# Mixing two attentions from one copy of x, on eight cores

## The chip, the cores and the metric

The kernel runs on all 8 cores of one Trainium2 chip. Each core computes 64 of the 512 tokens; there is no exchange between cores. The metric is the device time in microseconds of the slowest core. Engines are named as in the profile: PE is the matmul engine (TensorE), PEld its weight load, ACT is ScalarE, DVE is VectorE, POOL is GpSimd, SP is SyncE, which here only issues DMAs.

## The reference, cut to what matters

```python
h = _rms(x, norm_g)                      # x: 512 tokens x 2048 features
u = h @ w_in                             # queries, keys, values, forget gates, output gates
oa = _hgrn2_bidir(hq, hi, hf_fwd, hf_bwd, ...)       # gated recurrence, 8 heads, both directions
ya = (_rms(oa) * silu(hgate)) @ w_branch_a
ob = _neighbourhood_attention(q, k, v, na_rpb)       # 8 rows x 64 columns grid, 8 x 16 window
yb = (ob * silu(ngate)) @ w_branch_b
y = sigmoid(m_a) * ya + sigmoid(m_b) * yb
x = x + y @ w_out
x = x + (p @ w_ple) * sigmoid(_rms(x, ple_norm) @ w_ple_gate)
```

Both branches are linear in the values once their weights are known: the recurrence over a block of 64 own tokens is a 512 x 64 matrix per head too. So for each branch the kernel first forms `att.T @ x` (64 own tokens x 2048 features for each of 8 heads; this is "the mix"), and only then multiplies by the value weights `w_in[:, HI]` or `w_in[:, NV]` ("val"). Keys and gates of all 512 tokens are still projected in full.

## The kernel before, in words

**Units.** The program is a list of units, `PLAN`, numbered from 0, which all engines walk in the same order. A unit is one piece of 128 x 1024 float32 (512 KB) of a weight matrix, loaded by one DMA of SP, or one feature tile of x (128 x 512, 256 KB). The kinds are: `("own", g, k)`, a product of the 64 own tokens with tile k of group g; `("z", h, d, half)` and `("key", h, half)`, the forget gates and keys of head h for all tokens; `("x", b, k)`, the mix of branch b (0 the recurrence, 1 the neighbourhood) for feature tile k of 16; `("val", b, k)`, tile k of the values' product. `z`, `key` and `x` units are split into a high and a low part, so that three products of them reach float32 accuracy: ACT writes the high part (`split_hi`, L483), DVE the low part (`split_lo`, L669), and PE waits for it.

**Stages.** Units 0 to 175 are the head stage (`z`, `key` and `own` units interleaved). Then comes the mixing: x(0,0), x(0,1), val(0,0), x(0,2), val(0,1) and so on for branch 0, four small `own` units of the per-layer embedding (PLE) on the way, then the same for branch 1; it ends with unit 243. The last 96 units (244 to 339) are the `own` products of the branch, output and gate matrices ("the tail").

**Order of the work.** Each engine runs its own instructions strictly in program order. The small work of each head stands at a unit number given by the table `AT`: with `scale_keys=after(K1, 4, ...)` DVE scales the keys of head h when it comes to the unit 4 places behind `K1[h]`, the last unit of that head's keys. At one unit number DVE and ACT first split the unit (if it is split), and then do what `AT` puts there, head by head. DVE and ACT usually run some units ahead of PE. Where a step needs PE's result (`scale_keys` waits for unit `K1[h]`), everything behind it on that engine waits too. The units that matter here are:

| unit | what | unit | what |
|---|---|---|---|
| 164, 165 | key(6,0), key(6,1); `K1[6]` is 165 | 171 to 175 | the last five `own` units |
| 166 to 168 | three `own` units | 176 | the first x tile |
| 169, 170 | key(7,0), key(7,1); `K1[7]` is 170 | 207 | x(0,15), the last x tile of branch 0 |

**Buffers.** 33 buffers of 512 KB take the loads: 12 from the start, and 21 that lie over tensors which are no longer used from some unit on (`SPARE`, `SPARE_FROM`). SP issues the loads in order; each waits for the unit that used its buffer before. Four buffers come free only with the last x tile of branch 0, since they lie over that branch's mixing matrix `att_h_hl`.

**The small steps of a head** that are named below: `sigmoids`, `logs`, `far_decays`, `inner_decays`, `square_keys`, `key_norms`, `soft_exp` on ACT; `floor` (L716), `own_keys`, `cumulate` (L730 to L733), `distances` (L746), `level_sides`, `far_sides`, `sum_pairs`, `place_hgrn` (L793), `scale_keys` (L800), `scores`, `soft_norm`, `place_soft` on DVE; `key_squares`, `score`, `inner` (L1105), `far` (L1125, L1128), `fold_pairs` (L1112), `turn_prob` on PE. In `far`, rows of positions are in the order of tokens ("tok"), while keys and the softmax are in the order of grid columns ("col").

Of the kernel before, what the change touches and what calls it, by code (L numbers as in the profile page):

```python
# [38 lines left out]
P = 128  # L39
# [10 lines left out]
TILE_W = P // (S // GRID_W)  # L50
QW = 32
# [18 lines left out]
SPARE = (9, 3, 3, 4, 2)  # L70
# [18 lines left out]
def unit_plan():  # L89
# [18 lines left out]
    for b in range(2):  # L108

        for k in range(KT):  # L110
            plan.append(("x", b, k))
            if k:
                plan.append(("val", b, k - 1))
            if b == 0 and k == 11:
                own(G_PLE, 0, PT)
            if b and k == 0:
                own(G_PLE1, 0, PT)
        plan.append(("val", b, KT - 1))
# [27 lines left out]
def after(units, places, **others):  # L146
# [6 lines left out]
    own_keys=after(O1, 7, h0=6, h1=6, h7=6), logs=after(O1, 9, h0=8, h1=7, h7=8), cumulate=after(O1, 9, h0=8, h1=8, h7=8), distances=after(O1, 10, h0=9, h1=9, h7=9), far_decays=after(O1, 9, h0=12, h1=13, h7=11), inner_decays=after(O1, 11, h0=17, h1=13, h7=9),  # L153
    far_sides=after(O1, 10, h0=LAST[G_HQ] + 9 - O1[0], h1=13, h7=11), level_sides=after(PAIR, -1), inner=after(PAIR, -1, h0=0, h7=1), sum_pairs=after(PAIR, 0, h0=3, h1=2, h7=5),
    fold=after(PAIR, 0, h0=5, h1=2, h7=2), place=after(PAIR, 6, h0=9, h1=5),
# [11 lines left out]
SPLIT = [u for u in range(N_UNITS) if not PLAIN[u]]  # L167
WEIGHTS = np.cumsum([unit[0] != "x" for unit in PLAN]).tolist()
# [3 lines left out]
SPARE_FROM = (max(n for n, unit in enumerate(PLAN) if unit[0] in ("z", "key")), POS["x", 0, 2], POS["x", 0, 2], POS["x", 0, KT - 1], POS["x", 1, KT - 1])  # L172


def raw_plan():


    free = {b: b - RAW for b in range(RAW)} | dict(enumerate((n for n, count in zip(SPARE_FROM, SPARE, strict=True) for _ in range(count)), RAW))
    buffers, uses, before, count = [], [], [], [0] * (RAW + sum(SPARE))
    for u in range(N_UNITS):  # L180
        b = min(free, key=lambda b: (free[b], b))
        buffers.append(b)
        before.append(free[b])
        count[b] += 1
        uses.append(count[b])
        free[b] = u
    return buffers, uses, before
# [5 lines left out]
NORM_VALUES = (3, 3, 4)  # L193
TURN_VALUES = (9, 10)
COPY_O = (12, 12)

MIX_AT = 4
ATT_HALVES = (4, 10)
# [3 lines left out]
BANKS = {g: g % 2 for g in range(G_PLE)} | {G_PLE: 5, G_PLE1: 7, G_A: 0, G_A1: 1, G_B: 2, G_B1: 3, G_OUT: 4, G_OUT1: 5, G_GATE: 6, G_GATE1: 7}  # L202
Z_BANK, K_BANK, SCORE_BANK, INNER_BANK, TURN_BANK = (2, 3), 4, 5, 6, 7
MIX_BANK = (2, 3)
VALUE_BANK = (4, 6)
O_BANK = (7, 5)
# [6 lines left out]
def build_program():  # L213
# [5 lines left out]
    weights = dram("weights", [N_UNITS - 2 * KT, P, GW])  # L219
    x_feat = dram("x_feat", [KT, P, S])  # L220
    x_tok = dram("x_tok", [KT, P, 4, P])
    x_col = dram("x_col", [KT, P, 4, P])
# [10 lines left out]
    with ExitStack() as ctx:  # L233
# [48 lines left out]
        mix_t = sb("mix_t", [P, 2, H, OWN])  # L282
# [13 lines left out]
        with ExitStack() as heads:  # L296
# [5 lines left out]
            far_m = sb("far_m", [P, OTHERS], F32, heads)  # L302
            far_o = sb("far_o", [P, NOTH], F32, heads)
# [4 lines left out]
            own_a = sb("own_a", [P, OWN], F32, heads)  # L308
            att_h = sb("att_h", [P, 4, S], F32, heads)
# [5 lines left out]
        with ExitStack() as loaded:  # L315
# [23 lines left out]
            s_recip p_ready p_turned p_placed att_hi att_lo mix_done  # L339
# [13 lines left out]
        def raw(u):  # L353
            b = RAW_BUF[u]
            for place, n in zip((w_raw, spare_0, spare_1, spare_2, spare_3, spare_4), (RAW, *SPARE), strict=True):
                if b < n:
                    return place[:, b, 0:width(u)]
                b -= n

        def high(u):  # L360
            return w_hl[:, RAW + (ORDER[u] - 1) % HIGH, 0:width(u)]

        def low(u):
            b = RAW_BUF[u]
            for place, n in zip((w_hl, spare_0_low, spare_1_low, spare_2_low, spare_3_low, spare_4_low), (RAW, *SPARE), strict=True):
                if b < n:
                    return place[:, b, 0:width(u)]
                b -= n

        def width(u):  # L370
            return 4 * P if PLAN[u][0] == "x" else GW
# [17 lines left out]


# [25 lines left out]
        def _(sp):  # L416
            def load(u):
# [3 lines left out]
                unit = PLAN[u]  # L421
                if unit[0] == "x":
                    sp.dma_start(raw(u), (x_tok, x_col)[unit[1]][unit[2]].rearrange("p t c -> p (t c)")).then_inc(raw_ready[RAW_BUF[u]], 16)
                else:
                    sp.dma_start(raw(u), weights[WEIGHTS[u] - 1]).then_inc(raw_ready[RAW_BUF[u]], 16)  # L425

# [6 lines left out]
            for u in range(STARTED, N_UNITS):  # L433
                load(u)
# [40 lines left out]
        def _(act):  # L475
# [27 lines left out]
            def sigmoids(h):  # L503
# [6 lines left out]
                A(neg[:, :], sig[:, :], ACT.Sigmoid, scale=-1.0)  # L510
# [7 lines left out]
            def far_decays(h):  # L518
# [3 lines left out]
                A(far_m[:, :], cum_m[:, 0:OTHERS], ACT.Exp)  # L522
                A(far_o[:, :], cum_o[:, 1:NOTH + 1], ACT.Exp)
# [36 lines left out]
            def mix_copy(b, k):  # L560

                act.wait_ge(s["unit_done"], POS["x", b, k] + 1)
                n = KT * b + k
                if n >= 2:
                    act.wait_ge(s["unit_done"], POS["val", (n - 2) // KT, (n - 2) % KT] + 1)
                A(mix_t[:, k % 2], turned(MIX_BANK[k % 2]), ACT.Copy, scale=norm_col(k)).then_inc(s["mix_done"], 1)  # L566

# [33 lines left out]
            for u in range(STARTED, N_UNITS):  # L601
# [31 lines left out]
                if u == K1[H - 1] + ATT_HALVES[0]:  # L633
# [3 lines left out]
                for b in range(2):  # L637
                    for k in range(KT):
                        if u == POS["x", b, k] + MIX_AT:
                            mix_copy(b, k)  # L640
                if u == POS["x", 0, ATT_HALVES[1]] + 1:
                    att_high(1, slice(0, H * QW), [("p_placed", H)])
                if u == LAST[G_OH] + NORM_VALUES[0]:
# [4 lines left out]
                if u == POS["x", 1, TURN_VALUES[0]] + COPY_O[0] - 9:  # L648
                    o_copy(0)
                if u == LAST[G_ON] + COPY_O[1]:  # L650
# [15 lines left out]
        def _(dve):  # L666
# [31 lines left out]
            def norms():  # L698

                dve.wait_ge(s["rstd_ready"], 1)  # L700
                nc.vector.tensor_copy(rstd_col[:, :].rearrange("p (t b c) -> p t b c", t=S // P, c=TILE_W), by_column(rstd[OWN:P, :]))
# [47 lines left out]
            def own_keys(h):  # L749
# [4 lines left out]
                for d, o in enumerate((slice(OTHERS, S), slice(S + NOTH, S + OT0))):  # L754
                    last = TS(own_k[:, d, :], neg[:, o], dir_col(OML, h, d), None, ALU.mult)
# [16 lines left out]
            def far_sides(h):  # L772
                dve.wait_ge(s["far_exp"], h + 1)
                dve.wait_ge(s["q_ready"], 1)
                STT(far_m[:, :], neg[:, 0:OTHERS], dir_col(OML, h, 0), far_m[:, :], ALU.mult, ALU.mult)
                STT(far_o[:, :], neg[:, S:S + NOTH], dir_col(OML, h, 1), far_o[:, :], ALU.mult, ALU.mult)
# [129 lines left out]
            for u in range(STARTED, N_UNITS):  # L906
                if not PLAIN[u]:
                    split_lo(u)
                if u == STARTED:
                    norms()  # L910

                    nc.vector.memset(cum_m[:, 0:1], 0.0)
                    nc.vector.tensor_copy(cum_o[:, NOTH:NOTH + 1], pen[:, OTHERS + NOTH:OTHERS + NOTH + 1]).then_inc(s["cum_zero"], 1)
                if u == K1[0] + 4:
# [3 lines left out]
                    nc.vector.tensor_copy(rstd_own[OWN:P, :], turned(TURN_BANK)[OWN:P, 3:4, 0]).then_inc(s["tok_ready"], 1)  # L918
# [20 lines left out]
                if u == K1[H - 1] + ATT_HALVES[0]:  # L939
# [37 lines left out]
                if u == POS["x", 0, ATT_HALVES[1]] + 1:  # L977
# [37 lines left out]
        def _(pe):  # L1015
# [26 lines left out]
            def mix(u, b, k):  # L1042

                bank = ps[:, MIX_BANK[k % 2], :]
                for t in range(4):
                    if b == 0:
                        o, high, low = bank, att_h_hl[:, 0, t, :], att_h_hl[:, 1, t, :]
                    else:

                        o = bank.rearrange("p (h q) -> p h q", q=OWN)[:, :, QUERY0[t]:QUERY0[t] + QW]  # L1050
                        high, low = (att_n_hl[:, n, t, :].rearrange("p (h q) -> p h q", q=QW) for n in range(2))
                    c = slice(t * P, (t + 1) * P)
                    MM(o, hi(u, c), high, start=t == 0, stop=False, skip_group_check=True)  # L1053
                    MM(o, hi(u, c), low, start=False, stop=False, skip_group_check=True)  # L1054
                    mm = MM(o, lo(u, c), high, start=False, stop=t == 3, skip_group_check=True)  # L1055
                mm.then_inc(s["unit_done"], 1)

            def values(u, b, k):

                for j in range(H // 2):  # L1060
                    for c in range(2):
                        h = H // 2 * c + j
                        mm = MM(ps[c * OWN:(c + 1) * OWN, VALUE_BANK[b], j * P:(j + 1) * P], mix_t[:, k % 2, h], raw(u)[:, h * P:(h + 1) * P],  # L1063
# [44 lines left out]
            def fold_pairs(h):  # L1108

                pe.wait_ge(s["fold_set"], 1)  # L1110
                pe.wait_ge(s["pair_sum"], h + 1)
                MM(ps[OWN:P, TURN_BANK, 3 * OWN:4 * OWN], fold[:, 0:OWN], own_a[:, :], start=True, stop=True).then_inc(s["folded"], 1)  # L1112

            def far(h):

                pe.wait_ge(s["far_ready"], h + 1)
# [228 lines left out]
```

## Time and profile before

| | |
|---|---|
| median of 3 timed runs | 653.74 us (652.78 to 654.75) |
| the profiled execution | 650.63 us |
| its span on the slowest core, core 6 | 649.1 us (all cores 643.4 to 649.1) |
| PE, DVE, ACT busy | 599.9, 238.6, 229.4 us |
| read from HBM by a core | 177.40 MB |
| mean granted clock of PE by core | 0.991 to 0.999 |

The span runs from the first to the last instruction of a core; the 1.5 us between it and the execution's own time lie outside the instructions. All figures below are of core 6 unless another is named.

### The profile page before, as it was taken

The numbers are of one execution on the slowest core, as the hardware profiler recorded it, in microseconds if no ns is written. First come the engines' busy times: TensorE is split into PE (matmuls) and PEld (weight loads), VectorE is DVE, ScalarE is ACT, GpSimd is POOL, SyncE is SP. The second block draws the span as 40 slices with busy tenths as digits, with TensorE's granted clock in tenths as the row PEclk, the third lists the DMA queues.
The fourth block names the chain that finished last, engine by engine and source line by source line (L and its number), as shares of the span: only waits on it lengthen the run. The fifth ranks groups of instructions, "written<-read, shape, count | busy, mean of one in ns | idle before, by whom it ended". The sixth has DMA issues, their size and how long they took to land.

```text
span 649.1 us, 9758 instructions; the slowest of 8 cores (643.4 to 649.1 us)
## 1 busy us (share of the span) xinstructions
PE 599.9 (92%) x3407; PEld 367.9 (57%) x3407; DVE 238.6 (37%) x409; ACT 229.4 (35%) x316; POOL 10.3 (2%) x22
## 2 busy tenths in 40 slices
PE   2999999999999999999999999899989999867764
PEld 1775466666666666666666765677768843211110
DVE  2964147654445345345344455411232202001001
ACT  3954206445245245245245334523244300000001
POOL 1000000000000000000000000000000000000000
PEclk9999999999999999999999999899999999999999
DMA  7997999976876777876876745998989999999995
GB/s 224 342 294 213 337 337 326 325 255 208 268 250 210 272 250 225 279 244 241 260 258 226 253 140 156 339 328 266 316 244 324 340 323 333 341 323 339 331 321 211
DMA packets 52991, 179.62 MB, mean 277 GB/s; under 512 B 6080, under 2 KB 6080, under 8 KB 52944
## 3 DMA queue, kind: packets, MB, share of 16 engines
q1 hardware_dynamic: 51616, 174.64, 81.7%
q0 software_dynamic: 1328, 4.36, 2.2%
q8 instruction: 29, 0.48, 0.3%
q14 instruction: 18, 0.15, 0.1%
HBM read 177.40 MB, written 1.57 MB: 276 GB/s over the span
## 4 chain that ended last, share of the span: by engine, by line
PE 77%; DMA 12%; SPq 6%; issue 2%; ACT 2%; DVE 1%; ACTq 0%; DVEq 0%
PE ps L1025 21%; PE ps L1034 12%; PE ps L1036 11%; PE ps L1035 11%; DMA w_raw<-weights 7%; SPq L425 5%; PE ps L1063 5%; PE ps L1053 4%; PE ps L1054 3%; PE ps L1055 3%; DMA spare<-weights 3%; DMA x_in<-x_feat 2%; PE ps L1125 1%; PE ps L1077 1%; PE ps L1105 1%
## 5 line engine op out<-in xcount | busy, mean ns | idle before, releaser
L1034 PE MATMUL ps<-h_hl,w_hl 128*128 128x512 f32 (+1 forms) x384 | 144.6, 376 | 14.4 <-DVE w_hl L669 12.0
L1036 PE MATMUL ps<-h_hl,w_hl 128*128 128x512 f32 (+1 forms) x384 | 137.8, 359 | 0.0
L1035 PE MATMUL ps<-h_hl,w_hl 128*128 128x512 f32 (+1 forms) x384 | 137.8, 359 | 0.0
L1025 PE MATMUL ps<-w_raw,h_own 128*64 128x512 f32 x512 | 124.6, 601 | 0.0
L1034 PEld LDWEIGHTS ps<-h_hl,w_hl 128*128 128x128 f32 x384 | 73.3, 191 | 56.2 <-issue 46.8
L669 DVE TENSOR_TENSOR w_hl<-w_raw,w_hl 128x1024 fp32r<-128x1024 f32 (+1 forms) x62 | 68.0, 1101 | 56.3 <-ACT w_hl L483 55.9
L483 ACT ACTIVATE w_hl<-w_raw 128x1024 fp32r<-128x1024 f32 (+1 forms) x62 | 58.5, 955 | 70.3 <-DMA w_raw<-weights 60.1
L1036 PEld LDWEIGHTS ps<-h_hl,w_hl 128*128 128x128 f32 x384 | 73.6, 192 | 11.0
L1035 PEld LDWEIGHTS ps<-h_hl,w_hl 128*128 128x128 f32 x384 | 73.7, 192 | 10.3 <-issue 1.0
L1025 PEld LDWEIGHTS ps<-w_raw,h_own 128*64 128x64 f32 x512 | 34.7, 136 | 51.5 <-issue 49.7
L566 ACT ACTIVATE mix_t<-ps,vec 128x512 f32<-128x512 f32 x32 | 22.0, 686 | 65.9 <-PE ps L1055 65.8
L1025 PE MATMUL ps<-spare,x_t 128*64 128x512 f32 x80 | 21.4, 610 | 9.5 <-DMA spare<-weights 9.5
L1053 PE MATMUL ps<-att_h_hl,w_hl 128*128 128x512 f32 x64 | 27.3, 427 | 0.0
L669 DVE TENSOR_TENSOR spare_low<-spare,w_hl 128x512 fp32r<-128x512 f32 x18 | 12.3, 690 | 39.8 <-ACT w_hl L483 39.8
L1025 PE MATMUL ps<-spare,y_t 128*64 128x512 f32 x80 | 20.4, 606 | 6.3 <-DMA spare<-weights 6.1
L1054 PE MATMUL ps<-att_h_hl,w_hl 128*128 128x512 f32 x64 | 25.8, 403 | 0.0
L709 DVE TENSOR_TENSOR sig<-ps,rstd 128x512 f32<-128x512 f32 (+1 forms) x16 | 8.8, 553 | 35.3 <-PE ps L1036 35.3
L1053 PE MATMUL ps<-att_n_hl,w_hl 128*128 128x256 f32 x64 | 19.7, 308 | 1.7 <-DVE spare_low L669 1.7
L1025 PEld LDWEIGHTS ps<-spare,x_t 128*64 128x64 f32 x80 | 4.5, 134 | 25.7 <-issue 25.7
L510 ACT ACT_TABLE_LOAD x7 | 9.0, 1283 | 27.9 <-DVE sig L709 27.9
L1063 PE MATMUL ps<-spare,mix_t 128*64 128x128 f32 x272 | 18.6, 279 | 0.2 <-ACT mix_t L566 0.2
L1054 PE MATMUL ps<-att_n_hl,w_hl 128*128 128x256 f32 x64 | 18.1, 283 | 0.0
(184 smaller groups left out, 656.1 us busy)
## 6 DMA issues: line engine op xcount, KB each, us to landing
w_raw<-weights SPq DMA_DIRECT2D x229, 512.0 KB, 7.1
spare<-weights SPq DMA_DIRECT2D x79, 512.0 KB, 18.1
x_in<-x_feat SPq DMA_DIRECT2D x7, 512.0 KB, 14.7
spare<-x_col SPq DMA_DIRECT2D x10, 256.0 KB, 6.9
w_raw<-x_tok SPq DMA_DIRECT2D x8, 256.0 KB, 7.5
spare<-x_tok SPq DMA_DIRECT2D x8, 256.0 KB, 8.6
w_raw<-x_col SPq DMA_DIRECT2D x6, 256.0 KB, 7.6
both<-bias POOLq DMA_DIRECT2D x8, 128.0 KB, 5.4
```

The lines of the kernel that those rows point to most:

```text
L425: sp.dma_start(raw(u), weights[WEIGHTS[u] - 1]).then_inc(raw_ready[RAW_BUF[u]], 16)
L483: A(high(u), raw(u), ACT.Copy).then_inc(s["hi_done"], 1)
L566: A(mix_t[:, k % 2], turned(MIX_BANK[k % 2]), ACT.Copy, scale=norm_col(k)).then_inc(s["mix_done"], 1)
L669: TT(low(u), raw(u), high(u).bitcast(F32), ALU.subtract).then_inc(s["lo_done"], 1)
L1025: mm = MM(ps[c * OWN:(c + 1) * OWN, BANKS[g], :], side, raw(u)[:, halves(c)], start=first, stop=last)
L1034: MM(out_ps, hi(u, c), h_hl[:, kk, 0, tok], start=kk == 0, stop=False)
L1035: MM(out_ps, hi(u, c), h_low_tiles(kk)[:, tok.start // OWN:, :], start=False, stop=False)
L1036: mm = MM(out_ps, lo(u, c), h_hl[:, kk, 0, tok], start=False, stop=kk == KT - 1)
L1053: MM(o, hi(u, c), high, start=t == 0, stop=False, skip_group_check=True)
L1054: MM(o, hi(u, c), low, start=False, stop=False, skip_group_check=True)
L1055: mm = MM(o, lo(u, c), high, start=False, stop=t == 3, skip_group_check=True)
L1063: mm = MM(ps[c * OWN:(c + 1) * OWN, VALUE_BANK[b], j * P:(j + 1) * P], mix_t[:, k % 2, h], raw(u)[:, h * P:(h + 1) * P], start=k == 0 and ...
```

## The change

Both branches are now mixed from one copy of x whose tokens are in column order, `x_col`, with two feature tiles to a unit. The plan has 8 units `("x", i)` of 512 KB, in place of 32 of 256 KB, and 8 units `("mix", i)` without a load: x(i) mixes branch 0 for tiles 2i and 2i+1, mix(i) mixes branch 1 from the same data, two x units later, and the buffer is released only then (`RELEASE`). The plan is the same up to unit 175. From there it reads x0, val(0,0), val(0,1), x1, val(0,2), val(0,3), x2, mix0, val(0,4), val(0,5), val(1,0), val(1,1), x3, mix1 and so on; the PLE units stand behind val(1,5); then x6, x7 (unit 216), mix5, val(0,14), val(0,15), val(1,10), val(1,11), mix6, two vals, mix7 and two vals. The tail starts at unit 228 and ends with 323. There is one buffer less (32).

So that the recurrence's matrix also comes out in column order, ACT writes `neg`, `far_m` and `far_o` through a permuting pattern, `far` computes four full tiles and four half tiles on the half of the grid columns that is kept, and the own block is added by four products instead of one. The results of branch 1 have banks and copies of their own. The steps of heads 6 and 7 in `AT` have other places.

```diff
-SPARE = (9, 3, 3, 4, 2)
+SPARE = (8, 3, 3, 4, 2)
+LAG = 2
+NX = KT // 2
...
+    for i in range(NX + LAG):
+        if i < NX:
+            plan.append(("x", i))
+        if i >= LAG:
+            plan.append(("mix", i - LAG))
+        for b, n in ((0, i), (1, i - LAG)):
+            if 0 <= n < NX:
+                plan.extend(("val", b, k) for k in (2 * n, 2 * n + 1))
+        if i == NX // 2:
+            own(G_PLE, 0, PT)
+            own(G_PLE1, 0, PT)
...
-    scale_keys=after(K1, 4, h0=3, h1=5, h7=3), square_keys=after(K1, 5, h0=9, h1=7), key_sums=after(ATT, 3, h0=2, h1=4, h7=0), score=after(ATT, 4, h0=2), key_norms=after(ATT, 5, h1=9, h7=9),
-    scores=after(ATT, 8, h0=5, h1=9, h6=10, h7=9), soft_exp=after(ATT, 10, h0=11, h1=11, h6=12), soft_norm=after(ATT, 10, h0=11, h1=9, h6=12),
-    turn_prob=after(ATT, 10, h1=12, h7=14), place_soft=after(ATT, 17, h0=14, h1=14, h7=20),
+    scale_keys=after(K1, 4, h0=3, h1=5, h6=1, h7=2), square_keys=after(K1, 5, h0=9, h1=7, h6=1, h7=3), key_sums=after(ATT, 3, h0=2, h1=4, h6=2, h7=2), score=after(ATT, 4, h0=2, h6=2, h7=2), key_norms=after(ATT, 5, h1=9, h6=2, h7=4),
+    scores=after(ATT, 8, h0=5, h1=9, h6=3, h7=4), soft_exp=after(ATT, 10, h0=11, h1=11, h6=3, h7=5), soft_norm=after(ATT, 10, h0=11, h1=9, h6=4, h7=4),
+    turn_prob=after(ATT, 10, h1=12, h6=9, h7=7), place_soft=after(ATT, 17, h0=14, h1=14, h6=9, h7=8),
...
+RELEASE = [POS["mix", unit[1]] if unit[0] == "x" else n for n, unit in enumerate(PLAN)]
+SPARE_FROM = (max(n for n, unit in enumerate(PLAN) if unit[0] in ("z", "key")), POS["x", 0], POS["x", 0], POS["x", NX - 1], POS["mix", NX - 1])
...
-MIX_BANK = (2, 3)
+MIX_BANK = ((2, 3), (5, 7))
...
+            def mix_copies(b, i):
+                first, mixed, kind = (("h_first", "h_mixed", "x"), ("n_first", "n_mixed", "mix"))[b]
+                for n in range(2):
+                    if n == 0:
+                        act.wait_ge(s[first], i + 1)
+                        if i:
+                            act.wait_ge(s["unit_done"], POS["val", b, 2 * i - 1] + 1)
+                    else:
+                        act.wait_ge(s["unit_done"], POS[kind, i] + 1)
+                    A(mix_t[:, b, n], turned(MIX_BANK[b][n]), ACT.Copy, scale=norm_col(2 * i + n)).then_inc(s[mixed], 1)
...
+                for i in range(NX):
+                    if u == POS["x", i] + 1:
+                        mix_copies(0, i)
...
+                for t in range(4):
+                    mm = MM(ps[OWN:P, TURN_BANK, t * OWN:(t + 1) * OWN], fold_t[:, t, :], own_a[:, :], start=False, stop=True, skip_group_check=True)
...
                 for t in range(4):
-                    n = min(P, OTHERS - t * P)
-                    o = ps[0:n, TURN_BANK, t * OWN:(t + 1) * OWN]
-                    two = t * P >= OT0
-                    mm = MM(o, far_m[:, t * P:t * P + n], far_q[:, 0, :], start=True, stop=not two)
-                    if two:
-                        c = t * P - OT0
-                        mm = MM(o, far_o[:, c:c + n], far_q[:, 1, :], start=False, stop=True)
+                    c = slice(t * OWN, (t + 1) * OWN)
+                    MM(ps[:, TURN_BANK, c], far_m[:, t * P:(t + 1) * P], far_q[:, 0, :], start=t == 0, stop=False, skip_group_check=True)
+                for t in range(4):
+                    c = slice(t * OWN, (t + 1) * OWN)
+                    mm = MM(ps[OWN:P, TURN_BANK, c], far_o[:, t * OWN:(t + 1) * OWN], far_q[:, 1, :], start=False, stop=False, skip_group_check=True)
```

The places of the steps of heads 6 and 7 that move, as unit numbers:

| step | before | after | step | before | after |
|---|---|---|---|---|---|
| scale_keys 6 (DVE) | 169 | 166 | square_keys 6 (ACT) | 170 | 166 |
| key_sums 6, score 6 (PE) | 170, 171 | 169, 169 | key_norms 6 (ACT) | 172 | 169 |
| scores 6, soft_norm 6 (DVE) | 177, 179 | 170, 171 | soft_exp 6 (ACT) | 179 | 170 |
| turn_prob 6 (PE) | 177 | 176 | far_decays 7 (ACT) | 171 | 169 |
| fold 7 (PE) | 172 | 175 | key_sums 7, score 7 (PE) | 172, 176 | 174, 174 |
| scores 7, soft_norm 7 (DVE) | 181, 182 | 176, 176 | soft_exp 7 (ACT) | 182 | 177 |
| turn_prob 7 (PE) | 186 | 179 | place_soft 7 (DVE) | 192 | 180 |

Those of head 7 that do not move are `floor` and `own_keys` (166) and `cumulate` (168) on DVE, and `sigmoids` (167) and `logs` (168) on ACT. `distances` and `level_sides` (DVE, 169), and `inner_decays` (ACT, 169) stay as well.

## Rows read from the trace of the kernel before

**Rows 1.** The page, its table of 40 slices of the span.
```profile
PE   2999999999999999999999999899989999867764
...
DMA  7997999976876777876876745998989999999995
```

**Rows 2.** Stages of core 6: each engine's busy time, PE's clock, DMA share, GB/s.
```profile
357.00:400.00 43.00, 42.41 (x232) 29.61 (x230) 20.51 (x36) 15.12 (x20) 0.00 (x0) 1.00 0.52 169
...
472.40:642.40 170.00, 143.54 (x896) 66.79 (x898) 22.09 (x35) 27.70 (x46) 0.00 (x0) 1.00 0.98 324
```

**Rows 3.** The end of the chain of waits: start, length, what.
```profile
623.88 18.32 DMA spare<-weights
642.34 1.09 PE ps L1025 x4
```

**Rows 4.** SP's issues in order of time: start, length, line, operation, target and source.
```profile
472.47 0.33 SPq L425 DMA_DIRECT2D w_raw<-weights  x1
...
622.79 2.74 SPq L425 DMA_DIRECT2D spare<-weights  x2
```

**Rows 5.** The same of core 4, whose span is 643.4 us.
```profile
468.69 0.33 SPq L425 DMA_DIRECT2D w_raw<-weights  x1
```

**Rows 6.** DVE in order of time, units 165 to 170; in brackets its idle time.
```profile
369.68 0.87 DVE L716 TENSOR_SCALAR sig<-sig,lbw 128x512 f32<-128x512 f32 x2 [2.40 <-ACT sig L511]
...
375.16 1.20 DVE L669 TENSOR_TENSOR w_hl<-w_raw,w_hl 128x1024 fp32r<-128x1024 f32 x1
379.56 0.69 DVE L800 TENSOR_TENSOR k_t<-ps,rstd 128x512 f32<-128x512 f32 x1 [3.20 <-PE ps L1036]
380.17 1.29 DVE L746 TENSOR_TENSOR lev_k<-cum_w 128x128 f32<-128x128 f32 x6
...
385.58 1.22 DVE L669 TENSOR_TENSOR w_hl<-w_raw,w_hl 128x1024 fp32r<-128x1024 f32 x1
```

**Rows 7.** ACT in order of time, the same stretch.
```profile
366.63 1.28 ACT L510 ACT_TABLE_LOAD   x1 [8.96 <-DVE sig L709]
...
384.19 0.61 ACT L536 ACTIVATE k_sq<-k_t 128x512 f32<-128x512 f32 x1
```

**Rows 8.** PE in order of time, around units 166 to 170.
```profile
379.31 2.79 PE L1025 MATMUL ps<-w_raw,h_own 128*64 128x512 f32 x12
382.04 0.50 PE L1034 MATMUL ps<-h_hl,w_hl 128*128 128x512 f32 x1
...
387.72 1.07 PE L1077 MATMUL ps<-k_sq,ones 128*64 128x512 f32 x2
```

**Rows 9.** PE in order of time, the small products of head 7 and the first mixes.
```profile
395.30 0.69 PE L1105 MATMUL ps<-lev_q,lev_k 128*64 128x64 f32 x17
...
396.21 0.88 PE L1125 MATMUL ps<-far_q,far_m 128*128 128x64 f32 x6
...
397.25 0.33 PE L1125 MATMUL ps<-far_q,far_m 128*64 128x64 f32 x2
...
404.77 0.50 PE L1053 MATMUL ps<-att_h_hl,w_hl 128*128 128x512 f32 x1
...
409.72 0.43 PE L1093 MATMUL ps<-ident,both 64*128 64x64 f32 x4 [1.93 <-DVE both L822]
...
418.60 1.09 PE L1063 MATMUL ps<-w_raw,mix_t 128*64 128x128 f32 x16
419.62 0.50 PE L1053 MATMUL ps<-att_h_hl,w_hl 128*128 128x512 f32 x1
...
422.57 1.09 PE L1063 MATMUL ps<-w_raw,mix_t 128*64 128x128 f32 x16
```

**Rows 10.** PE in order of time, two tiles of branch 1.
```profile
482.24 0.39 PE L1053 MATMUL ps<-att_n_hl,w_hl 128*128 128x256 f32 x1
...
483.87 1.09 PE L1063 MATMUL ps<-spare,mix_t 128*64 128x128 f32 x16
```

**Rows 11.** A stretch of core 6, columns as in rows 2.
```profile
410.00:415.00 5.00, 5.00 (x21) 3.69 (x21) 2.37 (x4) 1.05 (x3) 0.00 (x0) 0.66 1.00 324
```

More of the change, by code:

```diff
@@ L180, in raw_plan @@
     for u in range(N_UNITS):
+        if PLAN[u][0] == "mix":
+            for v in (buffers, uses, before):
+                v.append(None)
+            continue
         b = min(free, key=lambda b: (free[b], b))
@@ L301, in build_program @@
             cum_w = sb("cum_w", [P, 2 * (OWN + 2)], F32, heads)
-            far_m = sb("far_m", [P, OTHERS], F32, heads)
-            far_o = sb("far_o", [P, NOTH], F32, heads)
+            far_m = sb("far_m", [P, S], F32, heads)
+            far_o = sb("far_o", [P, OT0], F32, heads)
             far_q = sb("far_q", [P, 2, OWN], F32, heads)
@@ L433, in _ @@
             for u in range(STARTED, N_UNITS):
-                load(u)
+                if PLAN[u][0] != "mix":
+                    load(u)
             for hf in range(2):
@@ L509, in sigmoids @@
                     act.wait_ge(s["ownk_ready"], h)
-                A(neg[:, :], sig[:, :], ACT.Sigmoid, scale=-1.0)
+                A(by_tile(neg, 0, 3 * ROWS // 2), sig[:, :].rearrange("p (b t c) -> p b t c", t=4, c=TILE_W), ACT.Sigmoid, scale=-1.0)
                 A(sig[:, :], sig[:, :], ACT.Sigmoid).then_inc(s["sigs_ready"], 1)
@@ L774, in far_sides @@
                 dve.wait_ge(s["q_ready"], 1)
-                STT(far_m[:, :], neg[:, 0:OTHERS], dir_col(OML, h, 0), far_m[:, :], ALU.mult, ALU.mult)
-                STT(far_o[:, :], neg[:, S:S + NOTH], dir_col(OML, h, 1), far_o[:, :], ALU.mult, ALU.mult)
+                for d, (far, last) in enumerate(((far_m, ROWS - 1), (far_o, ROWS // 2 - 1))):
+                    far = rows_of(far, 0, last)
+                    STT(far, rows_of(neg, d * ROWS, d * ROWS + last), dir_col(OML, h, d), far, ALU.mult, ALU.mult)
                 q = q_t[:, h, :].rearrange("p (a t) -> p a t", a=1).to_broadcast([P, 2, OWN])
@@ L1040, in head_tile, with mix @@
                         sum_squares(SUMS_BEHIND[u, k])
[L1042 to L1056, printed above, removed]
+            def mix(u, b, i):
+                for n in range(2):
+                    bank = ps[:, MIX_BANK[b][n], :]
+                    if i:
+                        pe.wait_ge(s[("h_mixed", "n_mixed")[b]], 2 * i - 1 + n)
+                    for t in range(4):
+                        if b == 0:
+                            o, high, low = bank, att_h_hl[:, 0, t, :], att_h_hl[:, 1, t, :]
+                        else:
+                            o = bank.rearrange("p (h q) -> p h q", q=OWN)[:, :, QUERY0[t]:QUERY0[t] + QW]
+                            high, low = (att_n_hl[:, m, t, :].rearrange("p (h q) -> p h q", q=QW) for m in range(2))
+                        c = slice((4 * n + t) * P, (4 * n + t + 1) * P)
+                        MM(o, hi(u, c), high, start=t == 0, stop=False, skip_group_check=True)
+                        MM(o, hi(u, c), low, start=False, stop=False, skip_group_check=True)
+                        mm = MM(o, lo(u, c), high, start=False, stop=t == 3, skip_group_check=True)
+                    mm.then_inc(s["unit_done" if n else ("h_first", "n_first")[b]], 1)
             def values(u, b, k):
```

170 lines of the change are left out of this document (78 added, 92 removed).

## The prediction

> **What bounds the kernel now.** I read the page first. Its slices show PE busy in nine tenths or more of nearly every slice up to the last quarter, and DMA full from the middle of the span on [rows 1]. So there are two limits, one behind the other, and the question is where one hands over to the other. The stages show it: before the mixing the DMA engines are about half busy, since each load waits for a buffer that PE still uses, and from 472.4 us on they are 98% busy, at 324 GB/s [rows 2]. The chain of waits ends the same way, with a DMA of 18.3 us and only 1.1 us of PE behind it, at 642.34 [rows 3]. The end of the span lies 6.76 us later.
>
> The hand-over has a reason in the code. Unit 207, the last x tile of branch 0, frees four buffers at once, and with unit 207's own that makes loads 234 to 238. SP issues load 234 at 472.47, and the last pair at 622.79 [rows 4]. From there on PE releases buffers faster than the DMA engines fill them. So the end is: **the time of that release, plus the loads behind it, plus 6.76 us**. Behind it are loads 234 to 339, 106 of them, four of them x tiles of half the size, so 104 whole ones in 642.34 - 472.47 = 169.87 us, 1.633 us each with all gaps. Core 4 agrees: its release is 3.8 us earlier and its span 5.7 us shorter, on the same 104 loads [rows 4, 5]. Everything that PE does before the release counts in full, and nothing that it does behind it.
>
> **The loads.** In the new plan the like release is the end of x7, unit 216, which frees four buffers. Loads 243 to 323 are left, 81 whole ones: 81 x 1.633 = 132.3 us, 37.6 us less than before. Before unit 216 the DMA engines are not full: a group of x, mix and four vals frees five buffers in 12.6 us (below), and five loads take 8.2. Behind it they stay full: four loads at 0 us, one more at 3, four by 7, one at 10, two by 12.5, three at 15.5 (the mix units free the x buffers), against one load per 1.63 us. PE still has 17.5 us of mixing behind unit 216, then 96 own units at 0.91 us (three in 2.73 [rows 8]), 105 us together, and that is hidden under 132 us of loads. A buffer less changes nothing in this.
>
> **Head stage, the moved steps.** This is the part that speaks against the change. `scale_keys` of head 6 stands at unit 166 now, one behind the unit that it waits for, and in DVE's order it is ahead of `floor` of head 7. Before, DVE did `floor` at 369.68 and the low part of unit 169 at 375.16, while PE was still busy with units 164 and 165, and only then waited 3.20 us for unit 165, to scale the keys at 379.56 [rows 6]. Now DVE waits for unit 165 first, and ACT does too, since `square_keys` of head 6 stands at 166 ahead of `sigmoids` of head 7 at 167. So the whole chain sigmoids, floor, logs, cumulate, low part of unit 169 starts when ACT has squared the keys: 379.56 + 0.69 on DVE, then 0.61 on ACT [rows 6, 7], with the gaps 380.9. Before it ran from 366.63 [rows 7] to 375.16 + 1.20 = 376.36 [rows 6], 9.75 us. So unit 169 can start at 390.65, in place of 382.04 [rows 8]: **8.6 us late**. PE fills about 2 us of it with head 6's `key_sums` and `score` (one `key_sums` alone took 1.0 [rows 8]), and is idle for 6.6.
>
> Rows 6 show DVE idle in front of `scale_keys` with nothing of the later work pulled ahead. The Trainium skill says the same in general ("TensorE: Matmul & The Clock Gate", section "Architectural detail: the array is 16x 32x32, not 1x 128x128"): ACT and DVE queues are strictly first in, first out. By that rule the sum stands as it is; if they could reorder, it would be the sum of the rival without the stall.
>
> Unit 170's low part comes behind `distances` and `level_sides`: 380.17 to 386.80, 6.6 us before [rows 6], so 390.6 + 6.6 = 397.2 now. Unit 169 takes 382.04 to 387.72 = 5.68 us [rows 8], to 396.3. Unless the clock drops: behind 1.93 us of idle [rows 9] core 6's granted clock was 0.66 over 5 us, so at the half level for 3.4 of them [rows 11], which costs 1.7 us. If this comes again, unit 169 ends at 397.9 and hides the wait for the split. I take unit 170 at 397.9.
>
> On this the Trainium skill has a rule (same page, section "HAM oscillation - how this bites in real kernels"): PE that waits between bursts of matmuls falls back to 1.2 GHz, and the next burst starts cold. By the rule the drop is to be expected here and the time is as above; without it, 0.6 us less.
>
> From there to x0: unit 170 5.6 us, `inner` 1.3 (28 passes; 17 took 0.69 [rows 9]), `far` 1.4 (8 passes at 0.12, 8 at 0.055, below), four own units 3.64, `key_sums` and `score` of head 7 1.75 (between 1.0, if they overlap, and 2.0), `fold` 0.45: 412.0. Unit 175 and `turn_prob` (0.91 and 0.43) hide placing and splitting the last head, so x0 starts at 413.4. It was 404.77 [rows 9].
>
> **The small products of each head.** A float32 product is two passes. Wide passes (128 columns of weights) stay 8 a head, 0.12 us each (six in 0.88 with the last one's length [rows 9]). Narrow ones (64 columns) were 6 a head (two of `far_m`, two of `far_o`, two of `fold`) and are 16. Their price is not plain: 0.03 us from the 17 passes of `inner`, which alternate between the halves of the array, 0.11 from the two narrow passes of `far_m` (0.33 us [rows 9]). The new ones all go to one half but carry few columns; I take 0.055, nearer the first, so 0.55 us a head. PE has no gap in the head stage, so seven heads ahead of this point move x0 by 3.9 (2.1 to 7.7), to **417.3**. The permuted writes cost ACT and DVE nothing in my sum: `scale_keys` reads and writes with runs of 16 elements and takes 0.69 us for 512 [rows 6], and both engines have slack in heads 1 to 5. The extra small steps of DVE at the start lie in idle time of DVE ahead of `scale_keys` of head 0. If each permuted step took twice as long, only `neg` would be in the late chain, 0.8 us.
>
> **The mixing.** A branch 0 tile took 419.62 to 422.57 = 2.95 us, a branch 1 tile 1.63, a val 1.02 [rows 9, 10]. In the first two a switch to the val's plain products is contained: an x unit has the shape of unit 169, 24 passes, 5.68 us with one switch, against 5.90 for two tiles. So a switch costs 0.22 us, and the new order has one a group in place of four. x and mix together are 5.46 + 2.82 + 0.22 = 8.5, four vals 4.1, a group 12.6. The first two gaps are short of cover: x(i+1) can be split only when ACT has copied x(i)'s second tile (0.69), then 1.05 high, 1.22 low, with gaps 3.1 us behind x(i)'s end, and PE has only two vals there, 2.0 us, and once `turn_prob`. So x1 and x2 start 8.7 us apart, 17.5 together, 1.8 of it stall. From x2 on mix and four vals (7 us) cover it. The sum: 17.5 + 12.6 (x2) + 4 x 12.6 (x3 to x6) + 3.6 (PLE) + 5.6 (x7) = 89.7. Unit 216 ends at 417.3 + 89.7 = **507.0**.
>
> The end is 507.0 + 132.3 + 6.8 = **646.1**, against 649.1: the release comes 34.5 us later, and 37.6 us of loads are gone. The profiled execution took 650.63, the median of the runs is 653.74; the difference of 3.0 us is taken off the median: **650.7 us**, 0.5% faster. Under 0.3% (2 us) I call it the same, which is about what this measurement can tell.
>
> **Rivals.**
> - *No stall at unit 169* (chance 0.15). It would need the chain to start before `scale_keys` of head 6 has its keys. For it: DVE stood idle for 3.20 us just there [rows 6], so there is room for the work if something lets it through. Against it: the order in the code, and that nearly all of the 9.75 us are work of the two engines. Release 9.2 us earlier: 641.5.
> - *Narrow passes as dear as wide ones* (0.13), in `far` and `fold` of all heads. At 0.12 the 80 extra passes cost 9.6 in place of 4.4, so 655.9, slower. For it: 0.11 between the two narrow `far_m` passes. Against: the passes of `inner`. It decides from 0.117 a pass.
> - *Each group waits for its split* (0.1): ACT does the high part of x(i+1) behind the copy of x(i), and then the copies of branch 1; if a val of branch 1 waits for these, or x(i+1) for its split, 1.1 us in five groups: 656.2. Against it: 7 us of cover.
> - *The loads left are dearer* (0.07): the change saves loads only as far as one still takes 1.633 us. With one buffer less and 4 KB rows only it could be 1.70, then 81 of them cost 5.4 more: 656.1. Core 4's 104 loads, less than 1.633 each, and the 324 GB/s over 170 us [rows 2] speak against it.
> - *The forecast* (0.55), with its own range 647.5 to 654.
>
> The range, 642.5 to 656, holds most of the first rival on one side, and the second and third's prices on the other. Faster by over 0.3%: the first rival and three fifths of the forecast's own cases, 0.5. Within: 0.26. Slower: 0.24.
>
> **What would show each step.** PE idle ahead of unit 169 for 6 to 7 us, released by DVE's split, with `scale_keys` ahead of `floor` in DVE's order. x0 some 12.5 us later than 404.77. Narrow passes of L1112's place 0.06 apart. Waits of about 1 us ahead of x1 and x2 and none later. x7's end near 507, DMA full from there, the last load some 132 us behind. HBM reads down by 4.2 MB. The prediction is wrong most easily by the stall: each us of it is a us of the end.

## The result and the profile after

Timed on the same chip as the kernel before, the changed kernel takes **0.9951** of its time (95% interval 0.993 to 0.9972). The medians, over the executions in which no die ran at a lower clock, are 651.2 us against 653.8; alone they would give 0.996, inside the interval. The forecast was 650.7 against 653.74, a ratio of 0.9953. A second measurement on another chip gave 0.9956 (below). A gain of half a per cent is what is left when two large things nearly cancel.

The profiled execution took 650.26 us, its span is 648.7 against 649.1 before. Chips differ by more than that: the kernel before took 653.3, 649.5 and 653.9 us on the three chips of the experiments. So the spans of two profiles taken apart don't measure this change; the ratios do, and intervals inside one profile.

The 40 slices of the page, answering [rows 1], and PE's clock:

```profile
PE   2999999999999999999999995989999999977664
PEclk9999999999999999999999996999999999999999
DMA  7998999987797796896896762699998899999995
HBM read 173.21 MB, written 1.57 MB: 269 GB/s over the span
```

The HBM reads are down by 4.2 MB, as forecast. The 25th slice (389 to 405 us) is new: PE busy for five tenths of it, at six tenths of the clock, and DMA at two tenths. Stages of core 4, the core of the page (the columns are those of [rows 2]):

```profile
357.00:400.00 43.00, 34.67 (x168) 24.70 (x166) 14.54 (x29) 14.56 (x20) 1.09 (x2) 0.90 0.63 193
507.40:642.00 134.60, 112.70 (x610) 42.82 (x609) 11.37 (x19) 13.03 (x21) 0.00 (x0) 1.00 0.98 322
```

Of 43 us PE was busy 42.41 before [rows 2], now 34.67. Behind the hand-over the DMA engines are as full as they were, for 134.6 us in place of 170. PE in order of time, units 166 to 169, answering [rows 8]:

```profile
384.30 2.80 PE L1049 MATMUL ps<-w_raw,h_own 128*64 128x512 f32 x12
386.93 0.59 PE L1104 MATMUL ps<-k_sq,ones 128*64 128x512 f32 x1
386.94 0.59 PE L1111 MATMUL ps<-k_t,nq_t 128*64 128x512 f32 x1
387.36 0.59 PE L1104 MATMUL ps<-k_sq,ones 128*64 128x512 f32 x1
387.37 0.59 PE L1111 MATMUL ps<-k_t,nq_t 128*64 128x512 f32 x1
396.29 0.77 PE L1058 MATMUL ps<-h_hl,w_hl 128*128 128x512 f32 x1 [8.33 <-DVE w_hl L685]
396.85 0.63 PE L1059 MATMUL ps<-h_hl,w_hl 128*128 128x512 f32 x1
397.28 0.63 PE L1060 MATMUL ps<-h_hl,w_hl 128*128 128x512 f32 x1
...
401.12 0.63 PE L1060 MATMUL ps<-h_hl,w_hl 128*128 128x512 f32 x1
401.55 0.49 PE L1058 MATMUL ps<-h_hl,w_hl 128*128 128x512 f32 x1
401.88 0.40 PE L1059 MATMUL ps<-h_hl,w_hl 128*128 128x512 f32 x1
```

There is the stall: three own units, `key_sums` and `score` of head 6, then 8.33 us of nothing, ended by DVE's low part of unit 169. All eight cores show 8.33 or 8.34. On this core the first twelve passes behind it start 0.43 us apart, the later ones 0.23: the granted clock was 0.50 at first, the 1.2 GHz level, as the stretch from 395 us on shows (columns as above).

```profile
395.00:400.00 5.00, 3.71 (x9) 2.98 (x10) 2.82 (x8) 3.68 (x7) 0.00 (x0) 0.50 0.01 2
```

The length of that slow stretch differs by core, from 6 passes to 12. DVE shows where the stall comes from, answering [rows 6]:

```profile
384.55 0.69 DVE L817 TENSOR_TENSOR k_t<-ps,rstd 128x512 f32<-128x512 f32 x1 [12.28 <-PE ps L1060]
389.36 0.87 DVE L732 TENSOR_SCALAR sig<-sig,lbw 128x512 f32<-128x512 f32 x2 [4.12 <-ACT sig L521]
...
394.84 1.20 DVE L685 TENSOR_TENSOR w_hl<-w_raw,w_hl 128x1024 fp32r<-128x1024 f32 x1
```

`scale_keys` (L817) stands ahead of `floor` (L732), and DVE waits 12.28 us for unit 165 with `floor` and the split queued behind. ACT does the same, answering [rows 7]: it squares the keys, and only then loads its table and starts `sigmoids`, which have no tie to those keys.

```profile
385.67 0.63 ACT L546 ACTIVATE k_sq<-k_t 128x512 f32<-128x512 f32 x1 [23.70 <-DVE k_t L817]
386.31 1.28 ACT L520 ACT_TABLE_LOAD   x1
```

The mixing: PE's only idle rows from 405 to 520 us, then, from the chain of waits, two places one group apart and its end, answering [rows 3]:

```profile
419.47 0.47 PE L1080 MATMUL ps<-att_h_hl,w_hl 128*128 128x512 f32 x1 [0.84 <-DVE att_h_hl L868]
...
428.50 0.47 PE L1080 MATMUL ps<-att_h_hl,w_hl 128*128 128x512 f32 x1 [0.90 <-DVE w_hl L685]
...
437.50 0.47 PE L1080 MATMUL ps<-att_h_hl,w_hl 128*128 128x512 f32 x1 [1.29 <-DVE w_hl L685]
```

```profile
446.08 3.64 PE ps L1090 x64
...
458.30 3.64 PE ps L1090 x64
...
624.08 17.76 DMA w_raw<-weights
641.97 1.09 PE ps L1049 x4
```

x0 starts at 419.47, behind 0.84 us of waiting until the last head is placed and split (`att_h_hl`); x1 and x2 wait 0.90 and 1.29 us for their splits, no later tile waits. A group takes 458.30 - 446.08 = 12.22 us. The release is the end of x7's last pass, and SP's next loads go out right behind it:

```profile
507.35 0.39 PE L1082 MATMUL ps<-att_h_hl,w_hl 128*128 128x512 f32 x1
```

```profile
507.82 4.23 SPq L434 DMA_DIRECT2D spare<-weights  x6
```

From 507.35 + 0.39 = 507.74 to the last landing at 624.08 + 17.76 = 641.84 are 134.1 us. Seven cores, whose chains end in such a landing, give 132.6 to 135.3. Counted as in the forecast, to PE's first pass behind the landing (641.97 here), it is 0.13 us more, 134.1 on the mean: 81 loads at 1.655 us.

### The profile page after: what moved, and what is told of

It is laid out like the page before. It is cut to its first block, busy times and chain, and to the rows that moved or that the text cites. A ratio compares the mean times of both kernels' runs of the same rounds, so it can differ in the third digit from the quotient of the medians.

```text
span 648.7 us, 9722 instructions; the slowest of 8 cores (644.3 to 648.7 us)
## 1 busy us (share of the span) xinstructions
PE 594.5 (92%) x3488; PEld 376.7 (58%) x3488; DVE 227.7 (35%) x392; ACT 218.5 (34%) x291; POOL 10.3 (2%) x22
## 4 chain that ended last, share of the span: by engine, by line
PE 70%; DMA 12%; SPq 11%; issue 2%; DVE 2%; ACT 2%; DVEq 0%; ACTq 0%
PE ps L1049 16%; PE ps L1058 12%; PE ps L1059 11%; PE ps L1060 11%; SPq L434 11%; DMA w_raw<-weights 10%; PE ps L1090 4%; PE ps L1080 4%; PE ps L1081 3%; PE ps L1082 3%; DMA x_in<-x_feat 2%; PE ps L1153 1%; DVE w_hl L685 1%; PE ps L1132 1%; ACT w_hl L493 1%
## 5 line engine op out<-in xcount | busy, mean ns | idle before, releaser
L685 DVE TENSOR_TENSOR w_hl<-w_raw,w_hl 128x1024 fp32r<-128x1024 f32 x54 | 65.8, 1221 | 80.2 <-ACT w_hl L493 80.0
L493 ACT ACTIVATE w_hl<-w_raw 128x1024 fp32r<-128x1024 f32 x54 | 56.1, 1051 | 80.1 <-DMA w_raw<-weights 69.5
L1049 PEld LDWEIGHTS ps<-w_raw,h_own 128*64 128x64 f32 x512 | 38.5, 136 | 48.6 <-issue 42.5
L1080 PE MATMUL ps<-att_h_hl,w_hl 128*128 128x512 f32 x64 | 25.8, 403 | 3.0 <-DVE w_hl L685 2.2
L1081 PE MATMUL ps<-att_h_hl,w_hl 128*128 128x512 f32 x64 | 25.1, 392 | 0.0
L546 ACT ACTIVATE k_sq<-k_t 128x512 f32<-128x512 f32 x8 | 5.0, 627 | 47.2 <-DVE k_t L817 47.2
L1082 PE MATMUL ps<-att_h_hl,w_hl 128*128 128x512 f32 x48 | 18.7, 390 | 0.0
L1080 PE MATMUL ps<-att_n_hl,w_hl 128*128 128x256 f32 x64 | 18.3, 286 | 0.0
L1049 PE MATMUL ps<-w_raw,x_t 128*64 128x512 f32 x48 | 12.9, 610 | 5.7 <-DMA w_raw<-weights 5.7
L1081 PE MATMUL ps<-att_n_hl,w_hl 128*128 128x256 f32 x64 | 18.1, 283 | 0.0
```

What stands on the lines that cost most here:

```text
L493: A(high(u), raw(u), ACT.Copy).then_inc(s["hi_done"], 1)
L685: TT(low(u), raw(u), high(u).bitcast(F32), ALU.subtract).then_inc(s["lo_done"], 1)
L1049: mm = MM(ps[c * OWN:(c + 1) * OWN, BANKS[g], :], side, raw(u)[:, halves(c)], start=first, stop=last)
```

## The experiments

Their theory is the forecast's: the end is the time of the release, plus the loads behind it, plus some 7 us (6.9 on nearly all cores of all runs). The release was late by a stall made by `scale_keys` of head 6, by narrow passes, and by the longer mixing. The rivals: the stall is hidden anyway, or other things of the change cost as much; it is PE's work behind the release, or all loads alike, that count. "x7's end" is the start of the last pass of x7's tile plus 0.39.

### The stall: undone, and put alone into the kernel before

**e1_keys_back** is the changed kernel with `scale_keys` of head 6 back at unit 169, and `square_keys` there too (it was at 170 in the kernel before):

```diff
-    scale_keys=after(K1, 4, h0=3, h1=5, h6=1, h7=2), square_keys=after(K1, 5, h0=9, h1=7, h6=1, h7=3), ...
+    scale_keys=after(K1, 4, h0=3, h1=5, h7=2), square_keys=after(K1, 5, h0=9, h1=7, h6=4, h7=3), ...
```

The steps that need these keys follow: `key_sums` and `score` of head 6 at 170, `key_norms`, `scores`, `soft_exp` and `soft_norm` at 171. So the softmax of head 6 is not back at its old places (177 to 179); e2 is the run that moves the two steps alone.

> The changed kernel, with the key and softmax steps of head 6 put back behind the late chain of head 7 (scale_keys at unit 169, square_keys 169, key_sums and score 170, key_norms, scores and soft_exp 171). The theory that the PE idle time of 8.3 us ahead of unit 169 counts in full at the end: that idle time goes to under 1 us, the clock drop behind it goes too, x7 ends 9 to 10 us earlier and the time is 9 us less than the changed kernel's, a ratio of 0.981 to before. Rival, that the end is set by the DMA engines' total of bytes, whenever PE frees the buffers: the time stays within 2 us of the changed kernel's, ratio 0.993 to 0.998. Rival, that head 6's softmax is then late and PE waits for it ahead of x0: 3 to 5 us come back, ratio 0.987.

Measured: **0.9813** (0.9795 to 0.9831), 640.5 us. PE's rows on core 4, the core of its page; the last three are its only idle rows from 370 to 520 us:

```profile
384.75 2.79 PE L1049 MATMUL ps<-w_raw,h_own 128*64 128x512 f32 x12
...
387.47 0.50 PE L1058 MATMUL ps<-h_hl,w_hl 128*128 128x512 f32 x1
...
409.26 0.47 PE L1080 MATMUL ps<-att_h_hl,w_hl 128*128 128x512 f32 x1 [0.75 <-DVE att_h_hl L868]
...
418.26 0.47 PE L1080 MATMUL ps<-att_h_hl,w_hl 128*128 128x512 f32 x1 [0.90 <-DVE w_hl L685]
...
427.26 0.47 PE L1080 MATMUL ps<-att_h_hl,w_hl 128*128 128x512 f32 x1 [1.29 <-DVE w_hl L685]
```

Unit 169 follows unit 168 with no gap and at the full clock. From that row of own units to x0 are 24.5 us on each core, against 33.9 to 35.2 (mean 34.4) in the changed kernel: the stall with its clock is 9.9 us. x7's end comes 10.0 us earlier on the mean (495.6 in place of 505.6), and 1.4% or 9 us show in the time. The rival that the stall is hidden anyway doesn't hold.

**e2_before_keys_moved** is the kernel before with only those two steps moved:

```diff
-    scale_keys=after(K1, 4, h0=3, h1=5, h7=3), square_keys=after(K1, 5, h0=9, h1=7), ...
+    scale_keys=after(K1, 4, h0=3, h1=5, h6=1, h7=3), square_keys=after(K1, 5, h0=9, h1=7, h6=1), ...
```

> The kernel before, with only scale_keys and square_keys of head 6 moved to unit 166, as in the change. The theory: PE waits 8 us or more ahead of unit 169 here too, the release of the last x tile of branch 0 comes 8.6 to 10 us later, and so does the end: ratio 1.014. The rival, that the stall needs the other moved steps of heads 6 and 7: no wait of more than 2 us ahead of unit 169, ratio 1.000.

Measured: **1.0179** (1.0162 to 1.0197), 665.36 us: 11.7 us slower, where some 9 were expected. Core 7, the core of its page:

```profile
391.23 0.77 PE L1034 MATMUL ps<-h_hl,w_hl 128*128 128x512 f32 x1 [9.20 <-DVE w_hl L669]
```

```profile
482.64 0.33 SPq L425 DMA_DIRECT2D w_raw<-weights  x1
```

The sign and place are right, the size is 2.7 us over: `key_sums` and `score` are later here, so PE is idle for 9.20 us, and the clock drop comes on top. From the first of unit 166's passes to the first x tile the kernel before takes 25.5 us on every core, and this one 36.2 to 37.6 (mean 36.9), so 11.5 of the 11.7 us stand there. The release is at 482.64, where it was at 468.69 and 472.47 on two cores before [rows 4, 5]. e1 and e2 price the idle time and the clock drop together; neither was tried without the other.

### The narrow passes

**e3_fold_thrice** counts each block of the own part three times, so 16 more narrow passes a head and nothing else:

```diff
-                for t in range(4):
+                for t in (0, 1, 2, 3) * 3:
```

> The changed kernel, with the four narrow products of fold_pairs issued three times over, so that the own block is counted three times: 16 narrow passes more per head, 128 in all, nothing else. At 0.055 us a pass PE has 0.88 us more per head, x7 ends 7 us later and the time is 7 us more: ratio 1.006 to before. At 0.12 us a pass (the rival, as dear as a wide pass): 15 us more, ratio 1.018. If small products hide beside the own units in the other half of the array: under 2 us more, ratio 0.997.

Measured: **1.0062** (1.0043 to 1.008), on the chip of e1, where the changed kernel wasn't run; from 0.9951 that is 1.1% or 7.3 us. The last `fold` ahead of x0, that of head 7, on core 1:

```profile
421.64 1.39 PE L1140 MATMUL ps<-own_a,fold_t 128*64 128x64 f32 x21
...
422.86 0.34 PE L1140 MATMUL ps<-own_a,fold_t 128*64 128x64 f32 x3
```

21 passes in 1.22 us: 0.058 each. From head 1 on each head adds 0.93 us for its 16 passes, again 0.058 each. x0 and x7's end come 7.4 us later than in the changed kernel, on the mean of the cores; with all 128 passes as dear as wide ones it would have been 15. That rival doesn't hold, and PE's time ahead of the release counts in full once more: 7.4 us there, 7.3 in the time.

### Which loads count

**e4_half_tail** brings only half of 16 late units (260 to 275), behind the release; **e5_half_mixing** half of 16 value units that stand ahead of it, whose products read the loaded half twice. Both leave PE's work as it is, and compute with part of the weights.

```diff
-                sp.dma_start(raw(u), src).then_inc(raw_ready[RAW_BUF[u]], 16)
+                n = 512 if 260 <= u < 276 else GW
+                sp.dma_start(raw(u)[:, 0:n], src[:, 0:n]).then_inc(raw_ready[RAW_BUF[u]], 16)
```

In e5 the condition is `PLAN[u][0] == "val" and RAW_USE[u] > 1 and u < 216`.

> The changed kernel, with half the bytes in 16 loads of the tail (units 260 to 275: only columns 0 to 511 are loaded, the products use what was in the buffer before in the other half). The theory, that the end is the release by x7 plus 1.633 us for each whole load behind it: 8 whole loads less, 13 us less, ratio 0.975 to before. The rival, that PE sets the end of the tail: no change, 0.995.

> The changed kernel, with half the bytes in 16 loads ahead of the end of x7 (val units 177 to 215 whose buffer was in use before; their products read the loaded half twice), the same number of bytes saved as in the run with half loads in the tail. The theory, that loads ahead of x7's end are covered: no change, ratio 0.994 to 0.997. The rival, that the total of bytes counts wherever they are: 13 us less, 0.975.

e5 took **0.9962** (0.994 to 0.9983): eight loads' worth of bytes ahead of the release are worth nothing that shows against 0.9951. e4 gives a trace but no ratio with an interval, so the same edit was run on another chip, beside the changed kernel:

> Half the bytes in 16 loads of the tail, again, since it got no ratio. By the trace of the first run, whose last landing came 122.5 us behind x7 and not 121: 11 us less than the changed kernel, ratio 0.978; 0.975 if a half load costs just half.

> The changed kernel again, as a measure for the other three on the same chip: ratio 0.995 to before.

r4 took **0.9784** (0.9765 to 0.9803), r1 **0.9956** (0.9928 to 0.9985). The same bytes saved behind the release are worth 1.7%, 11 us. Core 1 of r4, the last pass of x7 and the last landing:

```profile
506.51 0.39 PE L1083 MATMUL ps<-att_h_hl,w_hl 128*128 128x512 f32 x1
```

```profile
613.13 19.33 DMA w_raw<-weights
```

x7's end is where it was (505.9 on the mean, 506.3 in r1). The last load lands 125.6 us behind it on this core, the dearest; on the mean of the seven cores whose chains end in a landing it is 123.3, where r1 on the same chip has 134.6. In e4 the mean is 121.7, where e5 on the same chip, with whole loads behind the release, has 131.8. So it is the count of loads behind the release, not PE's work there, nor the loads of the whole kernel.

### The waits ahead of x1 and x2

**e6_keys_back_split_early** is e1, with ACT's high parts of x1 and x2 split one unit earlier:

```diff
+            EARLY = {POS["x", i] + 1: POS["x", i + 1] for i in range(2)}
...
-                if not PLAIN[u]:
+                if not PLAIN[u] and u not in EARLY.values():
                     split_hi(u)
+                if u in EARLY:
+                    split_hi(EARLY[u])
```

> As the run with head 6's steps put back, and ACT also makes the high part of x1 and x2 one unit earlier, ahead of the copies of the x unit before. The theory: the waits of 0.9 and 1.3 us ahead of x1 and x2 go, and nothing takes their place, 2 us less than without this: ratio 0.978. The rival: the copies of x0 and x1 come a split later (1.05 us) and PE waits for them ahead of the vals, so nothing is gained: the same time as without it, 0.981.

> Head 6's steps put back and early splits, again: 0.9775. The traces of the first run: x7 to the last landing 133.9 us.

Measured: **0.9775** (0.976 to 0.979), 638.69 us against e1's 640.5; on the other chip **0.9754** (0.973 to 0.9777). PE's only idle row from 370 to 520 us on core 6, and the end of that core's chain:

```profile
409.62 0.47 PE L1083 MATMUL ps<-att_h_hl,w_hl 128*128 128x512 f32 x1 [0.84 <-DVE att_h_hl L871]
```

```profile
612.01 17.75 DMA w_raw<-weights
629.90 1.09 PE ps L1052 x4
```

The two waits were 2.2 us in e1. From x0 to x7's end it is 86.0 us on every core where e1 has 88.3, so 2.3 are gone; the two ratios differ by 2.5 us, with an uncertainty of about 1.5. By its ratio this is the fastest version measured.

### One more gain that wasn't one

**e7_ple_behind_x7** is e6 with the four PLE units, which stand in the middle of the mixing, moved behind x7:

```diff
-        if i == NX // 2:
+        if i == NX:
```

> The run with head 6's steps put back and the early splits, and the four PLE units moved from behind val(1,5) to behind mix6, so behind x7. The PE work is the same. The theory: x7 ends 3.6 us earlier, and so does the end: ratio 0.972 (0.9775 without the move). The rival, that what counts is when all the mixing is over: no change, 0.9775.

Measured: **0.9812** (0.9792 to 0.9833) where 0.972 was expected: **the expectation missed**, and even the sign against e6 was wrong. The trace shows why. From x0 to x7's end it is 82.6 us where e6 has 86.0, so the 3.6 us are nearly there, but the last landing came 138.4 us behind x7's end on the mean of the cores, not 134.0. I had moved the units and forgotten their loads: four loads that were asked for ahead of the release now wait behind it. Counted so, 85 x 1.655 = 140.7 in place of 134.1, 6.6 us that eat more than PE's gain. On this chip a load is a little cheaper, 138.4 / 85 = 1.628. With this count on record, it was run again beside e6's kernel:

> The same with the PLE units behind x7. Theory, mended by counting the loads of this plan: 85 in place of 81 wait for x7 or later, so the 3.6 us that x7 comes earlier are taken back by 4 x 1.63 = 6.5 us of loads, partly: x7 to the last landing 138 to 139 us, the time 0 to 3 us more than without the move. The rival, that the first run fell on a chip with another ratio and the move is worth 3.6 us: ratio 0.972.

Measured: **0.9805** (0.9786 to 0.9824), 641.84 us, beside 0.9754 (r2), 3.3 us slower. Core 3, the core of its page, and the landing in its chain:

```profile
491.25 0.39 PE L1085 MATMUL ps<-att_h_hl,spare_low 128*128 128x512 f32 x1
```

```profile
611.20 18.97 DMA spare<-weights
630.31 5.09 PE ps L1052 x16
```

Mean over the cores: x7's end 490.4, where r2 has 493.5, and the landing 140.4 us behind it, 85 loads at 1.651, where r2 has 134.8. The forecast's own rule holds; the miss was mine in applying it.

## Why the prediction came out, step by step

The span is 648.7 where the sum gave 646.1. On the page's core x0 starts 2.2 us later than in the sum, the mixing is 1.4 shorter, the loads take 1.8 more. That the forecast of the time still came out to 0.5 us is luck of the base: the profiled execution before was 3.1 us below the median of its runs, that of after only 0.9 below its own (651.2), which is 2.2 of the 2.6. On the mean of the cores x0 is at 417.4, and the sum had 417.3, but that agreement is luck too: the sum started from core 6, the latest before (404.77, the mean is 403.2), so x0 moved by 14.2 us where the sum had 12.5. Term by term:

- **The sum of three parts** held. e1 and e3 change the first part (all up to x0), e6 the second (the mixing), e4 and e7 the third (the loads), and each came back at the end nearly in full. The saved loads were real: release to last landing was 169.9 us before (642.34 - 472.47 [rows 3, 4]), it is 134.1 now.
- **The late chain** was there, in the order told. Unit 169 starts 11.98 to 12.00 us behind the start of unit 166 on every core; the forecast had 390.65 - 379.31 = 11.34. From the end of the squares (385.67 + 0.63) to that of the low part (394.84 + 1.20) the chain takes 9.74 us, and I had 9.75. The 0.65 are around it: the squares end 1.75 us behind the start of `scale_keys`, not 1.34, and PE starts 0.25 us behind the low part, which the sum left out.
- **PE idle for 6.6 us** was mis-sized: 8.33. I let `key_sums` and `score` fill 2 us; the four products ran in 1.03 us, two and two side by side. That alone moves no end: x0 depends on when the chain is done, not on what PE does meanwhile.
- **The clock** fell as assumed, and its price was right on the mean. Unit 169's passes, first start to last, take 6.7 to 7.9 us by core, 7.2 on the mean, against 5.36 on every core before: 1.35 to 2.5 us, mean 1.8, where the sum had 1.7. The page's core is the dearest. The Trainium skill ("TensorE: Matmul & The Clock Gate", section "HAM oscillation — how this bites in real kernels") says that PE which waits between bursts of matmuls falls back to 1.2 GHz, so that the next burst starts cold; for this gap of 8.33 us the trace agrees on all eight cores. For the gap of 1.93 us from which I took the size, it was so on six cores of eight only (see the end). Without the drop the sum would have been 397.9 - 397.2 = 0.7 us less, where it says 0.6.
- **Unit 169 to x0** was 22.75 in the sum (413.4 - 390.65) and is 22.4 on the mean. Two terms were too large: `key_sums` and `score` of head 7 took 0.85 us, not 1.75, and `inner` 0.97, not 1.3. One was put at nothing: the sum had the placing and splitting of the last head hidden, and PE waits 0.75 to 0.84 us for it ahead of x0.
- **The narrow passes** themselves: 0.055 forecast, 0.058 measured (e3). Seven heads stand ahead of unit 166 and should make the cores 3.9 us later there; on the mean over the cores it is 5.2 (377.8 to 383.0). This is the largest term that was too small ahead of x0. From head 1 on a head costs 0.64 us more than before, not 0.55, which is 0.5 us in six heads. Head 0 costs 1.0 us, and 0.35 is there ahead of its first small product; what makes these two stays open.
- **The mixing**: 89.7 forecast, 88.3 on every core. The group was 12.22 us, not 12.6. x0 to x1 and x1 to x2 were 9.0 each where I had 8.7: the waits were there, 0.90 and 1.29 us.
- **The loads**: 1.655 us each and not 1.633, 1.8 us more in 81. This need not come from the change, as the rival of dearer loads had it: the kernel before with its two steps moved (e2) has 172.3 us on the mean for its 104 loads, 1.657 each, and the changed kernel's in e5, on another chip, cost 1.627. Between executions and chips the price differs by as much as the term was off.

So the mechanisms stood where the forecast put them, and several sizes did not; they erred both ways, and the closeness owes much to that and to the base. What the runs settle is the balance: without the stall the change gives 1.9% (e1, and the rival without a stall had 641.5/653.74 = 0.9813, a price that the stated range, from 642.5 on, leaves out), and the stall takes 1.4 of it.

## What to carry to other kernels

Where PE's limit hands over to the DMA engines', find the release at which the queue fills for good; the time is that moment plus the loads still to come, and each later edit is asked two questions: does it move the release, and does it move loads across it (e7 did the second unseen). A step that waits for PE must not be put ahead of an independent chain that PE itself will need next, on an engine that works in order: look who is queued behind it, not only how long it takes. When a change brings little, take out its most suspect part alone before it is judged: here that part cost three quarters of what the rest gave.

## What the runs showed of the hardware

**A load of half the width costs more than half.** 16 loads of 256 KB in place of 512 KB shortened the stretch from x7's end to the last landing by 11.3 us on the mean of the cores (r4 against r1) and by 10.1 (e4 against e5), each pair on one chip: 0.71 and 0.63 us a load. A whole one takes 1.66 and 1.63 there, so a half costs 0.95 to 1.0 us, some 0.6 of a whole, with rows of 2 KB in place of 4. Whether it is the length of the rows or the size of the transfer was not tried. The Trainium skill ("Perfetto Trace Analysis", section "DMA Optimizations") says that larger transfers use the bandwidth better, and that going from 2 KB to 4 KB can raise the throughput; the runs agree in direction.

**Products of 64 columns of weights can run in pairs.** Each of the two products of `key_sums` started 0.01 us apart from one of `score`, 512 columns each, and all four took 1.03 us (386.93 to 387.37 + 0.59), where the two of `key_sums` alone had taken 1.07 [rows 8].

**One gap, and not all cores lose the clock.** Behind the 8.33 us of idle time all eight cores of the changed kernel were at the half level for a while. Behind 1.9 us, ahead of `turn_prob` in the kernel before, six cores were (granted clock 0.74 to 0.76 from 408 to 414.5 us), while cores 3 and 4, idle for the same 1.92 and 1.93 us, stayed at 1.00. Behind the waits of 0.75 to 1.29 us ahead of x0, x1 and x2 none was: x0 to x7's end takes 88.2 to 88.3 us on every core. So a price of the clock drop read on one core, as I did, can be off by its whole size on another.
